# One-pass products for mixer B's bias and mask, seven more key blocks loaded in the prompt attention, another order of pages, and the top-k marking in parts

## The chip, the core and the metric

The kernel runs on one core of a Trainium2 chip. The metric is the device time of one execution in microseconds, the median of several runs. Smaller is better.

## What is computed

One layer of a hybrid decoder, for a prompt of 512 tokens and for 8 decoding sequences of 4 new tokens each (32 decode rows, 544 tokens together), in float32. Only the part between the projection and the output product is touched by the change.

Ahead of it stand a SwiGLU (1024 to 2816 to 1024), a layer norm and one combined projection. Behind it stand the output product `w_out`, a second SwiGLU, two layer norms and a gate. In between are two attentions:

- Mixer A has 12 heads of 64. A decode row attends to a window of 2048 cached rows of its sequence in three dilated patterns. The kernel reads, per sequence, 7 blocks of 128 cached rows, keys and values: 56 key blocks and 56 value blocks in all, each 128 x 768 floats (384 KB).
- Mixer B has 4 query heads and one shared key/value head. An indexer scores all 2048 + 4 positions of a sequence, the best 256 of each decode row are kept (`lax.top_k`), and the softmax runs over these. Its cache lies in pages of 128 rows behind a page table: 8 x 16 = 128 pages.

Both add a bias `rel_bias[bucket(distance), head]` from 32 buckets.

```python
score = indexer_scores(qi, wi, ki_all)
score = jnp.where(jnp.arange(total)[None, None, :] <= pos_q[None, :, None], score, -jnp.inf)
_, idx = lax.top_k(score, k_sel)                                   # k_sel = 256
logits = jnp.einsum('bthd,btkd->bthk', q, kg) + bias_b[t5_bucket(dist)]
p = jax.nn.softmax(logits, axis=-1)
```

Besides, the whole cache window of mixer A is copied to an output, shifted by four rows; those copies run as DMAs beside the matrix stages and not in the part that the change touches.

## The kernel before

The program is written by hand for each engine: every engine has its own list of instructions, and they meet only at semaphores, named by strings (`S["ka_t"]` and so on). The order of each list is the order of the work.

The matrix stages (`ffn1`, projection, `w_out`, `ffn2`, gate) split each float32 weight and activation into a rounded high part and a rest (type fp32r, which TensorE multiplies in one pass) and multiply three products of them. The products of the attention are mostly plain float32.

The stages around the change, in the order of time:

- **Prompt attention** (some 640 to 719 us of the profiled span). TensorE, ScalarE and VectorE work through 32 steps of scores, exponentials, transposes and values. SyncE issues, ahead of it, three key blocks of the decode attention into the first three slots of the ring `cache_a_ring` (`load_keys`, L509), then the one-hot table `onehots_b` and the constants `topk_consts`, and waits for the last prompt transposes (`pt_ps`) before it loads more. `decode_queries` (L1331) on VectorE builds the decode queries in between, at the eleventh step.
- **Key stage** (some 720 to 832 us). For each of 56 key blocks TensorE transposes six 128 x 128 tiles (L2034), ScalarE copies them out of PSUM in two instructions (L956, L957), and TensorE scores the block ahead of it against the queries (12 products, L2017). Fourteen blocks make one pair of sequences; behind each pair VectorE adds the bias, keeps the logits and their minimum (L1477, L1481; it waits for `ka_sc`), and ScalarE takes the exponential (`exp_a`, called in its list behind the copies of blocks 18, 32 and 46, and later for the last pair). A key block is loaded into one of five slots, so the load of block n waits until block n-5 is transposed (`ka_t`).
- The pages of mixer B (keys and values, 64 KB each, in runs of 256 bytes) are loaded into `kv_b_pages` in the same stage by two queues: the even ones by SyncE, between its key loads (at most five pages to four key blocks), the odd ones by GpSimd. For each page the engine first reads the page's number from `page_ids` into a register (`load_kv_page`, L395).
- **Top-k on VectorE** (same stretch). Each decode row's scores lie in four chunks. The loop over the four pairs (a = 0 to 3) does a part of it ahead of each pair's logits: 16 rounds of eight largest at a = 0 (`list_rounds`, L1400), 16 more, the merging and the counting at a = 1, and at a = 2 all 32 marking rounds (`mark_rounds`, L1459), followed by one instruction that turns the marks into a mask of 0 or -1e30 (L1470, `topk_dec_done`). At a = 3 there is nothing ahead of the logits.
- **Value stage** (some 832 to 902 us). 32 steps of 24 products (L2160), seven of each eight on two value blocks from a ring of seven slots; a value load waits until the pair seven blocks before it is used (`va_used`). Into the same steps TensorE puts mixer B: transposes of the page keys (L2049), scores (L2084), per four pages a bias product (one-hots by the bias table, 128 x 512, float32, `bias_b`, L2056) and a mask product (the top-k mask by a selection matrix, `mask_b`, L2067). They add into one PSUM bank. ScalarE copies the transposed page keys to `k_b_t`, which lies where the top-k lists lay, so its first copy waits for `topk_dec_done`. VectorE's list begins with `pt_out(1)`, the copy of the second group of transposed probabilities, for which TensorE waits before its first value product.
- Behind it come `w_out` and the rest.

## Time and profile before

| | |
|---|---|
| median of 3 runs | 1459.36 us (1457.75 to 1460.10) |
| profiled execution, its own time | 1457.22 us |
| its span | 1455.6 us |
| mean granted TensorE clock | 0.984 |
| TensorE matmul busy | 1369.6 us (94%) |
| VectorE busy | 552.5 us (38%) |
| ScalarE busy | 449.8 us (31%) |
| GpSimd busy | 627.3 us (43%) |
| chain that ended last, by engine | PE 82%, DVE 7%, POOL 4%, issue 2%, DMA 2%, ACT 2% |

PE is TensorE, PEld its weight loads, DVE VectorE, ACT ScalarE, POOL GpSimd, SPq the queue of instructions of SyncE. "Busy" is time with an instruction running. The chain follows the work that ended last back to its start.

### The profile page before, as it was taken

The numbers are of one execution on the slowest core, as the hardware profiler recorded it, in microseconds if no ns is written. First come the engines' busy times: TensorE is split into PE (matmuls) and PEld (weight loads), VectorE is DVE, ScalarE is ACT, GpSimd is POOL, SyncE is SP. The second block draws the span as 40 slices with busy tenths as digits, with TensorE's granted clock in tenths as the row PEclk, the third lists the DMA queues.
The fourth block names the chain that finished last, engine by engine and source line by source line (L and its number), as shares of the span: only waits on it lengthen the run. The fifth ranks groups of instructions, "written<-read, shape, count | busy, mean of one in ns | idle before, by whom it ended". The sixth has DMA issues, their size and how long they took to land.

```text
span 1455.6 us, 30734 instructions
## 1 busy us (share of the span) xinstructions
PE 1369.6 (94%) x12059; PEld 1264.5 (87%) x12059; DVE 552.5 (38%) x1340; ACT 449.8 (31%) x833; POOL 627.3 (43%) x431
## 2 busy tenths in 40 slices
PE   6999999999989999999877797989999999999988
PEld 5899999999979978975555565979999999999888
DVE  5222222210242336788899423262222222110454
ACT  2112222211153243348644421163222222111541
POOL 6334433455464655322565004543444443454642
PEclk9999999999999999999999998999999999999999
DMA  6299756766354623432299898444556567664121
GB/s 233 83 255 327 271 188 212 240 231 218 128 194 133 193 75 89 166 98 59 73 281 289 264 313 290 152 142 153 199 200 207 192 209 261 223 218 172 63 72 45
DMA packets 95775, 269.83 MB, mean 185 GB/s; under 512 B 36306, under 2 KB 36691, under 8 KB 95161
## 3 DMA queue, kind: packets, MB, share of 16 engines
q1 hardware_dynamic: 89000, 255.34, 52.0%
q0 software_dynamic: 5632, 10.50, 2.7%
q10 hardware_dynamic: 1040, 2.62, 1.2%
q8 instruction: 66, 1.08, 0.3%
q14 instruction: 37, 0.30, 0.1%
HBM read 259.78 MB, written 109.10 MB: 253 GB/s over the span
## 4 chain that ended last, share of the span: by engine, by line
PE 82%; DVE 7%; POOL 4%; issue 2%; DMA 2%; ACT 2%; SPq 1%; ACTq 0%; POOLq 0%; DVEq 0%
PE bank L1617 22%; PE bank L1621 22%; PE bank L1619 22%; DMA cache_a_ring<-in_cache_a 2%; POOL w_rest L577 2%; DVE idx_scores L1459 2%; PE bank L1665 2%; PE bank L2160 1%; PE bank L1667 1%; PE bank L1666 1%; PE bank L1967 1%; PE bank L1977 1%; PE bank L1989 1%; DVE idx_scores_left L1405 1%; PE bank L2034 1%
## 5 line engine op out<-in xcount | busy, mean ns | idle before, releaser
L577 POOL TENSOR_TENSOR w_rest<-w_raw,w_high 128x1024 fp32r<-128x1024 f32 (+2 forms) x159 | 410.4, 2581 | 596.9 <-ACT w_high L752 596.0
L752 ACT ACTIVATE w_high<-w_raw 128x1024 fp32r<-128x1024 f32 (+2 forms) x159 | 180.2, 1134 | 778.3 <-PE bank L1621 738.7
L1617 PE MATMUL bank<-x_high,w_high 128*128 128x272 f32 x1808 | 378.1, 290 | 13.2 <-POOL x_rest L587 11.9
L1621 PE MATMUL bank<-x_high,w_rest 128*128 128x272 f32 x1808 | 374.6, 289 | 0.0
L1619 PE MATMUL bank<-x_rest,w_high 128*128 128x272 f32 x1808 | 373.3, 288 | 0.0
L1617 PEld LDWEIGHTS bank<-x_high,w_high 128*128 128x128 f32 x1808 | 284.3, 189 | 21.5 <-issue 16.6
L1619 PEld LDWEIGHTS bank<-x_rest,w_high 128*128 128x128 f32 x1808 | 284.7, 189 | 0.0
L1621 PEld LDWEIGHTS bank<-x_high,w_rest 128*128 128x128 f32 x1808 | 282.8, 189 | 0.0
L1059 DVE SCALAR_TENSOR_TENSOR hidden<-silu_gate,bank 128x272 f32<-128x272 f32 x88 | 34.6, 435 | 389.1 <-ACT silu_gate L772 389.1
L1617 PE MATMUL bank<-hidden_high,w_high 128*128 128x272 f32 x616 | 127.7, 288 | 0.0
L1621 PE MATMUL bank<-hidden_high,w_rest 128*128 128x272 f32 x616 | 127.5, 288 | 0.0
L1619 PE MATMUL bank<-hidden_rest,w_high 128*128 128x272 f32 x616 | 127.0, 288 | 0.0
L1617 PEld LDWEIGHTS bank<-hidden_high,w_high 128*128 128x128 f32 x616 | 97.0, 188 | 0.2
L1619 PEld LDWEIGHTS bank<-hidden_rest,w_high 128*128 128x128 f32 x616 | 96.8, 189 | 0.0
L1621 PEld LDWEIGHTS bank<-hidden_high,w_rest 128*128 128x128 f32 x616 | 96.1, 189 | 0.0
L1080 DVE SCALAR_TENSOR_TENSOR y<-y,bank 128x272 f32<-128x272 f32 x42 | 16.5, 434 | 207.5 <-PE bank L1621 179.4
L2034 PE MATMUL bank<-consts_sb,cache_a_ring 128*128 128x128 f32 x336 | 51.4, 292 | 22.9 <-DMA cache_a_ring<-in_cache_a 22.1
L2034 PEld LDWEIGHTS bank<-consts_sb,cache_a_ring 128*128 128x128 f32 x336 | 37.8, 146 | 36.5 <-DMA cache_a_ring<-in_cache_a 30.9
L399 POOL DMA_DIRECT2D kv_b_pages<-in_cache_b x64 | 46.3, 723 | 41.7 <-issue 41.7
L1063 DVE CAST hidden_high<-hidden 128x544 f32 (+1 forms) x44 | 49.1, 1116 | 7.8 <-DVE hidden L1059 3.5
L956 ACT ACTIVATE k_a_t<-bank 128x512 f32<-128x512 f32 x56 | 33.4, 597 | 55.8 <-PE bank L2034 55.8
L719 POOL TENSOR_TENSOR attn_out_rest<-attn_out_t,attn_out_high 128x512 fp32r<-128x512 f32 x8 | 10.5, 1332 | 89.9 <-DVE attn_out_high L1508 89.9
(317 smaller groups left out, 1865.1 us busy)
## 6 DMA issues: line engine op xcount, KB each, us to landing
out_a_sample<-in_cache_a SPq DMA_DIRECT2D x73, 1344.0 KB
w_raw<-in_w_wi SPq DMA_DIRECT2D x88, 512.0 KB, 5.1
cache_a_ring<-in_cache_a SPq DMA_DIRECT2D x112, 384.0 KB, 5.0
w_raw<-in_w_wo SPq DMA_DIRECT2D x32, 704.0 KB, 5.3
w_raw<-in_w_w_in SPq DMA_DIRECT2D x26, 512.0 KB, 3.8
w_raw<-in_w_gate SPq DMA_DIRECT2D x8, 640.0 KB, 3.9
bias_toeplitz<-rev_bias POOLq DMA_DIRECT2D x32, 128.0 KB, 2.7
...
```

Source lines behind the costliest of these rows:

```text
L399: eng.dma_start(KVP[:, :, q, :], cache_b[bass.ds(page, 1), :, 0:2 * HD].rearrange("o p (s n) -> (o p) s n", s=2)).then_inc(kv_in[g // 4 + ...
L577: nc.gpsimd.tensor_tensor(rest_part(u0, i, j)[:, 0:tiles, :], RAW[:, slot, 0:tiles, :], high_part(u0, i, j)[:, 0:tiles, :].bitcast(F32), A ...
L752: nc.scalar.activation(high_part(u0, i, j)[:, 0:tiles, :], RAW[:, slot, 0:tiles, :], ACT.Copy).then_inc(S["hi_ready"], 1)
L956: nc.scalar.activation(KTA[:, n % 2, 0:512], BANK[b0][:, :], ACT.Copy)
L1059: last = v.scalar_tensor_tensor(half(HF, s, n), half(SG, s, n), 0.5, BANK[4 * s + 2 + n][:, 0:HALF], ALU.mult, ALU.mult)
L1063: v.tensor_copy(HH[:, bass.ds(c, 1), :], HF[:, s:s + 1, :]).then_inc(S["hh_done"], 1)
L1459: own.done(v.match_replace(SC[:], TOP[:, 8 * r:8 * r + 8], SC[:], PASSED))
L1617: mm(banks[n][:, 0:HALF], wh, xh[n], start=start, stop=False)
L1619: mm(banks[n][:, 0:HALF], wh, xl[n], start=False, stop=False)
L1621: last = mm(banks[n][:, 0:HALF], wl, xh[n], start=False, stop=stop)
L1665: mm(bank[:, 0:HALF], wh, xh, start=start, stop=False)
L2034: last = tr(BANK[2 * (n % 2) + c // 4][:, 128 * (c % 4):128 * (c % 4) + 128], AR[:, n % KEY_RING, 128 * c:128 * c + 128], IDENT)
```

## The change

It has five parts.

1. Seven more key blocks (3 to 9) get places of their own, `KX_LOW` and `KX_HIGH`, over parts of the projection that are no longer read, and are loaded in the prompt attention: three behind a wait for the prompt's indexer products (`ix_relu`) and the decode indexer's query blocks (`qblocks_done`), four behind the wait for the projection's output DMAs, which moves up. 46 blocks are left that are loaded from the end of the prompt attention on, instead of 53. The ring's turns are counted without the seven.
2. The pages come in another order: first those whose places lie over none of the seven early blocks (36 to 101), then the rest. In SyncE's loop (key blocks 12 to 55) eight pages follow block 12, four follow each of blocks 13 to 16, two follow block 17, and one follows each later block. GpSimd waits once for the ten early blocks to be transposed.
3. The bias table of mixer B is split in VectorE's `decode_queries` into a rounded part and a rest (two instructions), ScalarE rounds the one-hots and the selection matrix in the key stage (five and one instructions, behind the copies of blocks 22, 25, 28, 35, 38 and 23), and the mask is written as fp32r. Each bias product becomes two fp32r products, each mask product one.
4. The marking rounds are done in parts: 12 at a = 2, 18 at a = 3 ahead of the last pair's logits, and the last 2, with the instruction that makes the mask, behind them.
5. The value blocks take the ring's slots in another order, which follows from the count of ring loads.

```diff
 KEY_RING, VALUE_RING = 5, 7
-VALUE_SLOTS = (1, 2, 3, 4, 0, 5, 6)
+VALUE_SLOTS = (4, 0, 1, 2, 3, 5, 6)
+EARLY_RING, EARLY_EXTRA = 3, 7
+EARLY = EARLY_RING + EARLY_EXTRA
+N_RING = 56 - EARLY_EXTRA
+PAGES_FREE = (36, 102)
 N_VALUE_STEPS = 32
+ROUND_AT = (22, 25, 28, 35, 38)
 B_PROBS_FROM, B_VALUES_FROM, B_OUT_STEP = 19, 24, 28
...
         KTA = sb("k_a_t", [128, 2, WIDTH_A], at=split_at + KEY_RING * WIDTH_A * 4)
+        KX_LOW = sb("k_a_early_low", [128, 3, WIDTH_A], at=h_at)
+        KX_HIGH = sb("k_a_early_high", [128, 4, WIDTH_A], at=h_at + C_VA * T * 4)
         KTB = sb("k_b_t", [128, 2, 512], at=e_at + 2208)
...
         SEL_QUERY, RANK = TOPC[:, 0:128], TOPC[:, 128:384]
-        assert raw_at + 19968 + 1536 <= split_at
+        RELB_H = sb("rel_b_high", [128, 128], F32R, at=raw_at + 21504)
+        RELB_L = sb("rel_b_rest", [128, 128], F32R, at=raw_at + 22016)
+        OHR = sb("onehots_b_rounded", [128, 17, 128], F32R, at=raw_at + 11264)
+        SELR = sb("select_query", [128, 128], F32R, at=raw_at + 19968)
+        SCR = sb("idx_mask", [128, CHUNK_COLS + 8], F32R, at=e_at)
+        assert raw_at + 22016 + 512 <= split_at
...
         toe_in = [ctx.enter_context(nc.semaphore(f"toe_in{i}")) for i in range(4)]
+        early_in = [ctx.enter_context(nc.semaphore(f"early_in{i}")) for i in range(EARLY_EXTRA)]
         ar_in = [ctx.enter_context(nc.semaphore(f"ar_in{i}")) for i in range(VALUE_RING)]
...
+        PAGE_ORDER = list(range(PAGES_FREE[0], PAGES_FREE[1])) + list(range(PAGES_FREE[1], 128)) + list(range(PAGES_FREE[0]))
         def load_kv_page(eng, q):
...
-        KEY_LOADS = [len(range(slot, 56, KEY_RING)) if slot < KEY_RING else 0 for slot in range(VALUE_RING)]
+        KEY_LOADS = [len(range(slot, N_RING, KEY_RING)) if slot < KEY_RING else 0 for slot in range(VALUE_RING)]
+        def key_turn(n):
+            return n if n < EARLY_RING else n - EARLY_EXTRA
+        def key_of_turn(r):
+            return r if r < EARLY_RING else r + EARLY_EXTRA
+        def is_extra(n):
+            return EARLY_RING <= n < EARLY
+        def key_block(n):
+            if not is_extra(n):
+                return AR[:, key_turn(n) % KEY_RING, :]
+            e = n - EARLY_RING
+            return KX_LOW[:, e, :] if e < 3 else KX_HIGH[:, e - 3, :]
         def key_landed(n):
-            return ar_in[n % KEY_RING], 16 * (n // KEY_RING + 1)
+            if is_extra(n):
+                return early_in[n - EARLY_RING], 16
+            return ar_in[key_turn(n) % KEY_RING], 16 * (key_turn(n) // KEY_RING + 1)
...
             def load_keys(n):
-                if n >= KEY_RING:
-                    sp.wait_ge(S["ka_t"], n - KEY_RING + 1)
-                sp.dma_start(AR[:, n % KEY_RING, :], cache_rows(n, 0)).then_inc(ar_in[n % KEY_RING], 16)
+                if n >= EARLY and key_turn(n) >= KEY_RING:
+                    sp.wait_ge(S["ka_t"], key_of_turn(key_turn(n) - KEY_RING) + 1)
+                landed, _ = key_landed(n)
+                sp.dma_start(key_block(n), cache_rows(n, 0)).then_inc(landed, 16)
...
                 elif slot < KEY_RING:
-                    sp.wait_ge(S["ka_t"], 56 - (55 - slot) % KEY_RING)
+                    sp.wait_ge(S["ka_t"], key_of_turn(N_RING - 1 - (N_RING - 1 - slot) % KEY_RING) + 1)
                 else:
...
-            for n in range(3):
+            for n in range(EARLY_RING):
+                load_keys(n)
+            sp.wait_ge(S["ix_relu"], 3 * IDX_HEADS)
+            sp.wait_ge(S["qblocks_done"], 1)
+            for n in range(EARLY_RING, EARLY_RING + 3):
                 load_keys(n)
...
             sp.dma_start(TOPC[:], consts[:, 356:740]).then_inc(S["topc_in"], 16)
+            sp.wait_ge(S["proj_out"], 48)
+            for n in range(EARLY_RING + 3, EARLY):
+                load_keys(n)
             sp.wait_ge(S["pt_ps"], 2 * N_STEPS)
-            for n in range(3, KEY_RING):
+            for n in range(EARLY, EARLY + KEY_RING - EARLY_RING):
                 load_keys(n)
-            sp.wait_ge(S["proj_out"], 48)
             sp.wait_ge(S["new_rows_out"], 16 * 2 * DEC_BATCH)
...
             page_at = 0
-            for n in range(KEY_RING, 56):
+            for n in range(EARLY + KEY_RING - EARLY_RING, 56):
                 load_keys(n)
-                while page_at < min(64, (5 * (n - 4) + 3) // 4):
-                    load_kv_page(sp, 2 * page_at)
+                while page_at < (4 * (n - EARLY) if n <= EARLY + 6 else n + 9):
+                    load_kv_page(sp, PAGE_ORDER[2 * page_at])
                     page_at += 1
...
             pool.wait_ge(S["o_sb"], 8)
-            for q in range(1, DEC_BATCH * PAGES, 2):
-                load_kv_page(pool, q)
+            for i in range(1, DEC_BATCH * PAGES, 2):
+                if i == PAGES_FREE[1] - PAGES_FREE[0] + 1:
+                    pool.wait_ge(S["ka_t"], EARLY)
+                load_kv_page(pool, PAGE_ORDER[i])
...
+            def round_onehots(k0, k1):
+                act.wait_ge(S["oh_in"], 16)
+                nc.scalar.activation(OHR[:, k0:k1, :], OHB[:, k0:k1, :], ACT.Copy).then_inc(S["oh_rounded"], 1)
+            def round_selection():
+                act.wait_ge(S["topc_in"], 16)
+                nc.scalar.activation(SELR[:], SEL_QUERY, ACT.Copy).then_inc(S["topc_rounded"], 1)
             for n in range(56):
...
                     exp_a((n - 18) // 14)
+                if n in ROUND_AT:
+                    k0 = 4 * ROUND_AT.index(n)
+                    round_onehots(k0, min(k0 + 4, PAGES + 1))
+                if n == ROUND_AT[0] + 1:
+                    round_selection()
...
                 dve.wait_ge(S["lo_ready"], FIRST["w_out"])
+                relb = RELB[:].rearrange("p b h t -> p (b h t)")
+                own.done(v.tensor_copy(RELB_H[:], relb))
+                v.tensor_tensor(RELB_L[:], relb, RELB_H[:].bitcast(F32), ALU.subtract)
                 v.memset(QA[:], 0.0)
...
                 elif a == 2:
-                    mark_rounds(0, 32)
-                    v.tensor_scalar(SC[:], SC[:], PASSED_LIMIT, NEG, ALU.is_ge, ALU.mult).then_inc(S["topk_dec_done"], 1)
+                    mark_rounds(0, 12)
+                else:
+                    mark_rounds(12, 30)
                 dve.wait_ge(S["ka_sc"], 15 * (a + 1))
...
                                 AX.X, ALU.min).then_inc(S["ka_logits"], 1)
+            mark_rounds(30, 32)
+            v.tensor_scalar(SCR[:], SC[:], PASSED_LIMIT, NEG, ALU.is_ge, ALU.mult).then_inc(S["topk_dec_done"], 1)
...
                         last = tr(BANK[2 * (n % 2) + c // 4][:, 128 * (c % 4):128 * (c % 4) + 128],
-                                  AR[:, n % KEY_RING, 128 * c:128 * c + 128], IDENT)
+                                  key_block(n)[:, 128 * c:128 * c + 128], IDENT)
                     last.then_inc(S["ka_t"], 1)
...
-            relb = RELB[:].rearrange("p b h t -> p (b h t)")
             def bias_b(j):
...
                 if j == 0:
-                    pe.wait_ge(S["oh_in"], 16)
+                    pe.wait_ge(S["oh_rounded"], len(ROUND_AT))
                     pe.wait_ge(S["ka_logits"], 4)
...
                     pe.wait_ge(S["b_kept"], j)
-                mm(BANK[7][:, 0:nk], relb, OHB[:].rearrange("p k n -> p (k n)")[:, 512 * j:512 * j + nk],
-                   start=True, stop=False, skip_group_check=True)
+                onehots_j = OHR[:].rearrange("p k n -> p (k n)")[:, 512 * j:512 * j + nk]
+                mm(BANK[7][:, 0:nk], RELB_H[:], onehots_j, start=True, stop=False, skip_group_check=True)
+                mm(BANK[7][:, 0:nk], RELB_L[:], onehots_j, start=False, stop=False, skip_group_check=True)
...
                     pe.wait_ge(S["topk_dec_done"], 1)
-                    pe.wait_ge(S["topc_in"], 16)
+                    pe.wait_ge(S["topc_rounded"], 1)
                 at = CHUNK_AT[min(j, 3)]
                 c0 = 0 if j < 4 else CHUNK
-                mm(BANK[7][:, 0:nk], SEL_QUERY[at:at + 32, :], SC[at:at + 32, c0:c0 + nk], start=False, stop=True,
+                mm(BANK[7][:, 0:nk], SELR[at:at + 32, :], SCR[at:at + 32, c0:c0 + nk], start=False, stop=True,
                    skip_group_check=True).then_inc(S["b_logits"], 1)
...
             def scores_b(g):
```

## Rows read from the trace of the kernel before

**Rows 1.** The page, part 2: GB/s that the DMA engines moved, 40 slices of 36.4 us.

```profile
GB/s 233 83 255 327 271 188 212 240 231 218 128 194 133 193 75 89 166 98 59 73 281 289 264 313 290 152 142 153 199 200 207 192 209 261 223 218 172 63 72 45
```

**Rows 2.** Timeline of SyncE, 715 to 840 us. Columns: start, duration, engine, line, operation, tiles.

```profile
720.90 0.57 SPq L512 DMA_DIRECT2D cache_a_ring<-in_cache_a  x1
...
760.04 0.47 SPq L512 DMA_DIRECT2D cache_a_ring<-in_cache_a  x1
761.25 0.38 SPq L399 DMA_DIRECT2D kv_b_pages<-in_cache_b  x1
761.67 0.47 SPq L512 DMA_DIRECT2D cache_a_ring<-in_cache_a  x1
...
773.50 1.52 SPq L399 DMA_DIRECT2D kv_b_pages<-in_cache_b  x2
...
824.81 0.47 SPq L512 DMA_DIRECT2D cache_a_ring<-in_cache_a  x1
...
826.45 11.80 SPq L522 DMA_DIRECT2D cache_a_ring<-in_cache_a  x11
```

**Rows 3.** DMA in three stretches: 780 to 800, 800 to 826, 880 to 896 us.

```profile
DMA packets 5370, 5.95 MB, mean 298 GB/s; under 512 B 3792, under 2 KB 3792, under 8 KB 5366
...
DMA packets 6476, 6.34 MB, mean 244 GB/s; under 512 B 4786, under 2 KB 4786, under 8 KB 6473
...
DMA packets 2013, 5.52 MB, mean 345 GB/s; under 512 B 228, under 2 KB 228, under 8 KB 2010
```

**Rows 4.** Busy time in 730 to 740 us: PE, PEld, DVE, ACT, POOL, clock, DMA share, GB/s.

```profile
730.00:740.00 10.00, 7.96 (x80) 5.77 (x78) 9.58 (x19) 3.89 (x10) 6.13 (x9) 0.83 1.02 309
```

**Rows 5.** Source view of the page loads L399 on GpSimd.

```profile
L399 POOL DMA_DIRECT2D kv_b_pages<-in_cache_b x64: 722/722/747, 721.3 to 798.0; - x64
```

**Rows 6.** Source view of the key loads L512: issue to landing, us, min/median/max.

```profile
DMA to landing us min/median/max: 3.5/4.8/6.5
```

**Rows 7.** Timeline of VectorE, key stage. In brackets: idle time before, and its releaser.

```profile
747.49 0.69 DVE L1477 CUSTOM_DVE_ANT_0 logits_a<-bank,bias_a 128x512 f32<-128x512 f32 x1 [1.86 <-PE bank L2024]
...
814.94 0.45 DVE L1470 TENSOR_SCALAR idx_scores<-idx_scores 128x552 f32<-128x552 f32 x1
...
831.87 0.69 DVE L1477 CUSTOM_DVE_ANT_0 logits_a<-bank,bias_a 128x512 f32<-128x512 f32 x1 [15.09 <-PE bank L2024]
...
833.26 0.73 DVE L1488 COPY probs_a_t<-bank 128x384 f32<-128x384 f32 x2
```

**Rows 8.** Source view of the marking rounds L1459 on VectorE.

```profile
L1459 DVE MATCH_REPLACE8 idx_scores<-topk_lists,idx_scores x32: 716/718/720, 788.5 to 814.2; 128x552 f32<-128x552 f32 x32
```

**Rows 9.** Timeline of TensorE, end of the key stage and the value stage.

```profile
818.78 0.92 PE L2017 MATMUL bank<-k_a_t,q_a_blocks 128*32 128x128 f32 x12 [2.76 <-ACT k_a_t L957]
...
829.11 0.88 PE L2034 MATMUL bank<-consts_sb,cache_a_ring 128*128 128x128 f32 x6
...
831.32 0.46 PE L2024 MATMUL bank<-k_a_new_t,q_a_blocks 128*32 128x32 f32 x15
...
834.10 0.86 PE L2160 MATMUL bank<-cache_a_ring,probs_a_t 128*32 128x128 f32 x24 [0.86 <-issue]
...
836.27 1.12 PE L2064 MATMUL bank<-onehots_b,rel_b 128*128 128x512 f32 x2
837.32 0.43 PE L2084 MATMUL bank<-k_b_t,q_b_blocks 128*32 128x128 f32 x8
...
843.35 1.12 PE L2075 MATMUL bank<-idx_scores,topk_consts 32*128 32x512 f32 x2
...
899.90 0.86 PE L2160 MATMUL bank<-cache_a_ring,probs_a_t 128*32 128x128 f32 x24 [2.94 <-DMA cache_a_ring<-in_cache_a]
```

**Rows 10.** Busy time, columns as in rows 4, value stage and first matrix stage.

```profile
834.10:875.00 40.90, 39.96 (x669) 26.21 (x669) 9.39 (x27) 11.45 (x20) 0.00 (x0) 1.00 0.92 314
100.00:200.00 100.00, 100.00 (x801) 100.00 (x800) 21.23 (x32) 22.60 (x33) 40.58 (x17) 1.00 0.81 282
```

**Rows 11.** Timeline of VectorE in `decode_queries`.

```profile
662.13 0.26 DVE L1336 COPY k_a_new_t<-proj 128x192 f32<-128x192 f32 x1
```

2 lines of the change are left out of this document (1 added, 1 removed).

## The prediction

> **What bounds the kernel now.** I read the page first, then the decode attention's stretch queue by queue, since everything the change touches lies there. The page's slices [rows 1] show some 280 to 310 GB/s in the slices from about 728 us on, and only 59 to 98 GB/s in three slices of the prompt attention just ahead: DMA time is free before 720 us and scarce behind it.
>
> The key stage (720 to 832 us) is paced by SyncE, not by TensorE. One key load and one page load take 1.63 us of its list (760.04 to 761.67, [rows 2]); of this a page is 0.38 us of issue and 0.75 us of reading its number, and two pages in a row take 1.52 us in all, so one more page is 1.14 us. Four keys and five pages are 3 x 1.63 + 2.77 = 7.66 us, or 248 GB/s of SyncE's own traffic (1.90 MB in that time). Behind 800 us, when GpSimd's pages have stopped [rows 5], the DMAs moved 244 GB/s [rows 3]: what SyncE asked for. Ahead of it GpSimd adds a page per 1.22 us (64 from 721.3 to 798.0, 54 GB/s), together 302 asked, and 298 moved in 780 to 800 us [rows 3], 309 in 730 to 740 us [rows 4]. So SyncE's list is the bound nearly everywhere, and the mixed traffic that was asked for got through.
>
> VectorE runs beside it without idling, but for 1.86 us ahead of the first pair's logits [rows 7]: ranking, merging, 32 marks. That made the third pair's logits late, TensorE stood for 2.76 us at 816 to 818.78 [rows 9], and then worked off the full ring without a break until 831.8. The last key load was issued at 824.81 [rows 2], and the last scores ended at 831.78 [rows 9], 6.97 us later. An undisturbed last block would take the landing (4.8 us, [rows 6]) and 829.11 to 831.78 = 2.67 us on TensorE, 7.5 us: the stall cost nothing that the last load did not cost anyway.
>
> The value stage is TensorE's in its first part (39.96 us busy of 40.90 in 834.1 to 875, at 314 GB/s [rows 10]) and the loads' in its last (345 GB/s in 880 to 896 us [rows 3], the last step at 899.90 waiting 2.94 us for its block [rows 9]).
>
> **The change, part by part.** Times are those of the profiled execution, 1457.22 us, which lies 2.14 us under the median of 1459.36; I subtract from both alike.
>
> *Key stream.* The loop begins at 720.90 as before [rows 2] (blocks 10 and 11 take the place of 3 and 4 just ahead). Blocks 12 to 16 carry 24 pages: 24 x 1.14 + 5 x 0.49 = 29.8 us, plus 0.6 us that I allow for the first page number, so block 17 is issued at 751.3; with its two pages (2.77) block 18 is at 754.1. TensorE meanwhile has ten blocks in memory and is in no hurry. From there each key costs 1.63 us: 37 steps, block 55 at 814.4. That is the fast end. In 754 to 798 us it asks for (393 + 65.5 KB) / 1.63 us = 281, plus GpSimd's 54: 335 GB/s, which no mixed stretch shows. If the mix gets 305 (between 298 and 309, [rows 3, 4]), SyncE's part is 251, a key 1.83 us, 24 keys until 798 and 13 more at 1.63: block 55 at 819.2. If the rest stays at that pace, 823. With five slots and loads of up to 6.5 us [rows 6] a ring turn of 5 x 1.63 = 8.2 us leaves little for a wait. I take 818, nearer to the middle value since 345 GB/s have been moved [rows 3] and 335 is under that. With 6.97 us behind it the last scores end at 825.0 instead of 831.8: **6.8 us** earlier (bounds 1.8 and 10.4).
>
> The Trainium skill ("DMA: Bandwidth & Descriptors", "Why small descriptors are slow (HBM only)") puts an overhead of 27% on a 256-byte descriptor, which is a page's run here. It would make 335 GB/s weigh as 335 + 0.27 x 94 = 360, over the 345 of the pure stretch, and put the key pace at some 1.7 us and block 55 at about 816.5. The rows' own 244 to 309 show no such ceiling reached.
>
> *VectorE.* Ranking ends 1.86 us earlier, since the first pair is scored long before: second logits end at 786.5, 12 marks of 0.83 us (32 from 788.5 to 814.2 give 25.7 / 31 [rows 8]) at 796.5. Third logits need block 41, scored at about 797 + 7 = 804, end 805.5; 18 marks end at 820.5, 4.5 us before the last pair is scored. So the 2.76 us stall goes and VectorE bounds nothing, with 4.5 us to spare; at the fast end the margin is about the same, as both ends move.
>
> Behind the last logits, however, stand now two marks (1.66 us) and the mask instruction (0.45 us, [rows 7]); in VectorE's list they are ahead of `pt_out(1)`, which began at 833.26, right behind the logits [rows 7], and for which TensorE waits with its first value product (834.10, [rows 9]). This wait grows by **2.1 us**, all of it on the path; ScalarE's first `k_b_t` copy waits for the same mask, but is needed only at 837.3. Bounds 2.1 and 3.3: a TensorE that has stood may come back slow. Before, behind its 2.76 us, 12 products took 0.92 us [rows 9], and 730 to 740 us, with waits for blocks, had a granted clock of 0.83 [rows 4], a part of it at 1.2 GHz. I leave this 1.2 us out of the value, as most waits of before passed without it. Net first value product: 834.1 - 6.8 + 2.1 = 829.4.
>
> *Products.* A bias product takes 1.05 us (836.27 to 837.32), a mask product as much (both rows say 1.12, [rows 9]). An fp32r product of 272 columns takes 124.8 ns (801 in 100 us, [rows 10]), one of 512 columns so 235 ns. Bias 1.05 to 0.47, mask 1.05 to 0.235, four times each: 2.3 + 3.3 = 5.6 us less TensorE work in 836 to 871 us (the fifth of each is 32 columns wide and left out). All of it counts only if the blocks come: the stretch would have to move 12.8 MB in 35.3 us, 364 GB/s. At 345 it takes 37.2 us, 3.7 saved; at 330, 38.9, so 2.0. I take **2.8 us** (bounds 0.5 and 5): TensorE's work here shrinks under the loads', and what it still waits for then is the ring.
>
> *Costs elsewhere.* The two instructions on the bias table (128 x 128; a copy of 128 x 192 took 0.26 us, [rows 11], so with their waits 0.3 to 0.7) lie in VectorE's list of the prompt attention, which VectorE nearly fills: **0.5 us** lost. Seven blocks, 2.75 MB, join the prompt attention's DMAs, 8 to 9 us of DMA time at 310 GB/s in a stretch at 59 to 98 [rows 1]; the bias rows loaded by GpSimd there are wanted two head pairs later, so 0 (at worst 1). ScalarE's six roundings (some 0.6 us each, by the length of a 128 x 512 copy) lie in slack, as TensorE there waits for blocks: 0, at worst 0.6. New page order, GpSimd's wait for ten blocks (true by 735 us, reached at about 760), semaphore changes: 0. The waits that SyncE passes ahead of the early loads (`ix_relu`, `qblocks_done`, `proj_out`) are over by 640 us; behind them stand only `onehots_b` and the constants, wanted after 745.
>
> Sum: -6.8 + 2.1 - 2.8 + 0.5 = **-7.0 us**. 1457.2 - 7.0 = 1450.2 for the profiled execution, 1452.4 for the median.
>
> **Rivals.**
> A. *Everything gets through.* Block 55 at 814.4, the value blocks at 345 GB/s: -10.4 + 2.1 - 4 + 0.3 = -12, 1447.4. For it: 345 is measured. Against: no mixed stretch over 309.
> B. *The value stage keeps the end.* Its loads can't start sooner than slots come free, and value blocks were asked for from 826.45 on while TensorE still scored; afterwards TensorE is one block behind the loads, the slots free up late, and the 2.1 us fall on an empty queue. Then the stage is longer by 2 us, the products save 0.5, and with a key stream at 821 the sum is -3.8 + 2.1 + 2 - 0.5 + 0.5 = +0.3 to -2, about 1458.5.
> C. *Slower: the page burst starves the DMAs.* In 721 to 754 us SyncE moves five keys and 26 pages, some 165 GB/s with GpSimd's. Left for the time from 754.1 on are 38 keys, 38 pages of SyncE's and 35 of GpSimd's: 19.7 MB. At 244 GB/s, the rate of the last 26 us [rows 3], the last block lands at 834.9, is scored at 837.5, and the sum is +5.8 + 2.1 - 2.8 + 0.5 = +5.6: 1465. It decides from a mean under 263 GB/s, where landing passes 829. Against: 244 was what was asked, and 298 and 309 were moved.
> D. *TensorE's clock.* With 5 us between blocks of 1.4 us work in 735 to 755 us it will fall to 1.2 GHz there, as in [rows 4]; that stretch has slack. If it stays low into the dense end and again behind the longer wait for `pt_out(1)`, it costs 2 to 3 us: 1455. "TensorE: Matmul & The Clock Gate" of the Trainium skill ("Why this matters for your kernels") warns of long idle gaps between bursts; the trace agrees only in [rows 4] and at 818.78 [rows 9].
>
> **How the numbers follow.** Forecast with D's part as its upper edge (-3.5 to -10.5): 0.62. A: 0.14. B: 0.17. C: 0.05. That it does nothing visible for other reasons: 0.02. A measurement can tell 0.2%, 2.9 us. Faster by more: forecast, A and a third of B, 0.81. Same: most of B and the rest, 0.14. Slower: C, 0.05. The range holds A's value and most of B's: 1447 to 1458.5, with C and B's end left out.
>
> **What would show it.** Right: SyncE's last key load near 818, last key score near 825, first value product 4.4 us behind it and not 2.35, no ScalarE wait at block 46, bias pair near 0.5 us and mask near 0.25, TensorE waiting for value blocks already before 875. Wrong: key loads spaced 2 us behind 760 (the bandwidth ceiling, C), a prompt attention that ends after 720 by more than 0.5 us, or a value stage longer than the 65.8 us from first product to last block.

## The result and the profile after

The changed kernel takes 1456.31 us (median of 18 runs) beside 1459.89 us for the kernel before (18 runs of the same session): ratio 0.9975, 95% interval 0.9964 to 0.9986, so about 3.6 us (2 to 5) faster. The forecast was 7.0 us. The sign was right, and the median lies inside the stated range, but the size was half of what was forecast. One run, of e10 below, took 2547.45 us where its others took 1449 to 1456, and is left out of its ratio.

The profiled execution of after took 1457.13 us (span 1455.4 us, mean clock 0.976), that of before 1457.22 us (1455.6 us, 0.984): one profile of each shows no gain, since before's happened to lie 2.7 us under its median and after's 0.8 us over it. So I cut each profile at six marks (first score product of the prompt attention; first transpose of the key stage; last key load; end of the last score; first value product; last `out_a` scaling), and took a second profile of both kernels (runs e8 and e12 below).

Three marks of before are its rows in [rows 2, 9]. The other three stand here, with its wait at `decode_queries` between the first two (start us, duration us, engine, line, operation, out and in; in brackets idle time before it and what ended it):

```profile
640.83 4.32 PE L1967 MATMUL bank<-proj 64*128 64x128 f32 x16 [1.30 <-DVE k_b_high_half L1329]
...
665.54 1.31 PE L1967 MATMUL bank<-proj 64*128 64x256 f32 x4 [1.33 <-DVE small L1382]
...
719.99 1.53 PE L2034 MATMUL bank<-consts_sb,cache_a_ring 128*128 128x128 f32 x12 [0.79 <-DVE attn_out_t L1366]
...
902.06 0.62 DVE L1516 TENSOR_SCALAR out_a<-bank,small 128x384 f32<-128x384 f32 x1 [4.22 <-PE bank L2160]
```

The same first two marks of after, on TensorE; its others are in the rows further below:

```profile
641.28 2.88 PE L2033 MATMUL bank<-proj 64*128 64x128 f32 x16 [1.30 <-DVE k_b_high_half L1389]
...
724.70 1.53 PE L2100 MATMUL bank<-consts_sb,cache_a_ring 128*128 128x128 f32 x12 [0.80 <-DVE attn_out_t L1429]
```

| us | before, twice | after, twice | moved (means) | forecast |
|---|---|---|---|---|
| prompt attention | 79.16, 80.61 | 83.42, 83.03 | +3.3 | +0.5 |
| key stage to the last key load | 104.82, 104.72 | 102.10, 101.22 | -3.1 | -6.8 with the next |
| last key load to last score | 6.97, 7.24 | 6.89, 6.69 | -0.3 | |
| last score to first value product | 2.32, 2.31 | 4.43, 4.44 | +2.1 | +2.1 |
| value stage to the last scaling | 67.96, 68.60 | 63.93, 62.64 | -5.0 | -2.8 |
| sum | | | -3.0 | -7.0 |

The sum of the parts, -3.0, fits the -3.6 of the medians. One term was met, two came out worse and one better.

The timeline of VectorE, of the changed kernel, at its waits in the prompt attention and behind it:

```profile
655.25 0.28 DVE L1445 CUSTOM_DVE_ANT_0 logits<-bank,bias_toeplitz 128x128 f32<-128x128 f32 x1
657.36 0.29 DVE L1445 CUSTOM_DVE_ANT_0 logits<-bank,bias_toeplitz 128x128 f32<-128x128 f32 x1 [1.82 <-PE bank L2043]
...
662.94 1.34 DVE L1397 MEMSET q_a_blocks<- 128x1536 f32 x1 [0.27 <-issue]
...
810.61 0.69 DVE L1541 CUSTOM_DVE_ANT_0 logits_a<-bank,bias_a 128x512 f32<-128x512 f32 x1 [9.71 <-PE bank L2090]
...
833.88 0.69 DVE L1541 CUSTOM_DVE_ANT_0 logits_a<-bank,bias_a 128x512 f32<-128x512 f32 x1 [6.97 <-PE bank L2090]
...
835.28 0.08 DVE L1522 MATCH_VALUE_LOAD idx_scores<-topk_lists,idx_scores 128x8 f32 x1
...
902.05 0.62 DVE L1582 TENSOR_SCALAR out_a<-bank,small 128x384 f32<-128x384 f32 x1 [3.69 <-PE bank L2225]
```

VectorE stands 1.82 us in a stage that it nearly fills. The row names TensorE, but the transposes L2043 had long been done; what came last was a DMA (in e8, the second profile of the same kernel, this wait is 1.30 us and put down to `bias_toeplitz<-rev_bias`). `decode_queries` begins its memset at 662.94. Lower down, VectorE waits 9.71 and 6.97 us ahead of the third and the last logits: it bounds nothing there, as forecast, and the two marks begin at 835.28, behind the last logits.

The DMA view, 640 to 662 us, of the changed kernel (out and in, queue, count, size, median us from issue to landing):

```profile
bias_toeplitz<-rev_bias POOLq DMA_DIRECT2D x8, 128.0 KB, 6.0
```

In before the same eight loads landed in 2.7 us, and the windows view showed (from:to, length, busy us of PE, PEld, DVE, ACT and POOL with counts, then granted clock, DMA share, GB/s):

```profile
bias_toeplitz<-rev_bias POOLq DMA_DIRECT2D x8, 128.0 KB, 2.7
...
640.00:660.00 20.00, 18.96 (x146) 11.91 (x148) 17.49 (x77) 17.53 (x57) 4.42 (x8) 0.91 0.53 176
```

TensorE's timeline and the windows of the changed kernel, with the same columns:

```profile
667.85 1.83 PE L2033 MATMUL bank<-proj 64*128 64x256 f32 x4 [3.32 <-DVE small L1445]
669.76 1.51 PE L2043 MATMUL bank<-consts_sb,logits 128*128 128x128 f32 x6
...
640.00:660.00 20.00, 17.59 (x141) 11.28 (x142) 15.99 (x69) 16.48 (x54) 4.43 (x8) 1.00 0.97 314
660.00:670.00 10.00, 6.59 (x51) 3.77 (x48) 9.43 (x52) 5.37 (x19) 1.30 (x3) 0.91 0.02 7
670.00:680.00 10.00, 10.00 (x72) 6.41 (x71) 6.86 (x29) 7.26 (x24) 1.94 (x4) 0.75 0.19 53
...
770.00:790.00 20.00, 17.07 (x238) 12.40 (x239) 18.65 (x69) 12.21 (x28) 11.55 (x17) 0.99 1.04 318
...
800.00:810.00 10.00, 8.43 (x120) 6.09 (x122) 0.87 (x3) 5.16 (x14) 2.16 (x3) 1.00 1.04 326
810.00:820.00 10.00, 8.46 (x134) 6.15 (x124) 9.05 (x27) 6.03 (x15) 0.00 (x0) 1.00 0.86 244
...
838.10:843.10 5.00, 4.97 (x65) 3.28 (x66) 0.00 (x0) 0.60 (x1) 0.00 (x0) 0.66 0.64 177
...
868.10:878.10 10.00, 9.18 (x197) 7.03 (x193) 3.59 (x10) 3.69 (x5) 0.89 (x1) 1.00 1.00 381
```

The seven early blocks fill the DMAs in 640 to 660 us: share 0.97 at 314 GB/s, where before moved 176 at 0.53. TensorE then waits 3.32 us at `decode_queries` (1.33 in before) and comes back at a lower granted clock, 0.91 and then 0.75. In 770 to 790 and 800 to 810 us the mixed traffic runs at 318 and 326 GB/s, over the 309 seen before; in 810 to 820, when GpSimd has no pages left, at 244 [as rows 3]. Behind the longer wait at 838 the first 5 us have a granted clock of 0.66.

SyncE's timeline (L549 loads keys, L414 pages):

```profile
725.60 0.37 SPq L549 DMA_DIRECT2D cache_a_ring<-in_cache_a  x1
726.98 9.32 SPq L414 DMA_DIRECT2D kv_b_pages<-in_cache_b  x8
736.34 0.47 SPq L549 DMA_DIRECT2D cache_a_ring<-in_cache_a  x1
737.55 4.57 SPq L414 DMA_DIRECT2D kv_b_pages<-in_cache_b  x4
742.16 0.60 SPq L549 DMA_DIRECT2D cache_a_ring<-in_cache_a  x1
...
761.58 0.55 SPq L549 DMA_DIRECT2D cache_a_ring<-in_cache_a  x1
...
826.80 0.47 SPq L549 DMA_DIRECT2D cache_a_ring<-in_cache_a  x1
```

Block 12 is issued at 725.60, block 13 only at 736.34 behind eight pages, block 18 at 761.58, block 55 at 826.80. TensorE around the end of the key stage:

```profile
833.23 0.46 PE L2090 MATMUL bank<-k_a_new_t,q_a_blocks 128*32 128x32 f32 x15
...
838.12 0.88 PE L2225 MATMUL bank<-cache_a_ring,probs_a_t 128*32 128x128 f32 x24 [2.98 <-issue]
...
839.98 1.51 PE L2225 MATMUL bank<-cache_a_ring,probs_a_t 128*32 128x128 f32 x24
...
848.47 0.49 PE L2140 MATMUL bank<-idx_mask,select_query 32*128 32x512 f32 x1
848.89 0.66 PE L2115 MATMUL bank<-consts_sb,kv_b_pages 128*128 128x128 f32 x4
...
850.34 0.50 PE L2129 MATMUL bank<-onehots_b_rounded,rel_b_high 128*128 128x512 f32 x1
850.68 0.40 PE L2130 MATMUL bank<-onehots_b_rounded,rel_b_rest 128*128 128x512 f32 x1
851.01 0.42 PE L2149 MATMUL bank<-k_b_t,q_b_blocks 128*32 128x128 f32 x8
```

The last score ends at 833.69, the first value product begins 4.43 us later. A bias pair takes 850.34 to 851.01, 0.67 us, and a mask product 0.42 us to the next start; both took 1.05 us before [rows 9].

### The profile page after: what moved, and what is told of

It reads as the page before. It is cut to its first block, busy times and chain, and to the rows that moved or that the text cites. A ratio compares the mean times of both kernels' runs of the same rounds, so it can differ in the third digit from the quotient of the medians.

```text
span 1455.4 us, 30735 instructions
## 1 busy us (share of the span) xinstructions
PE 1370.8 (94%) x12054; PEld 1268.2 (87%) x12054; DVE 553.1 (38%) x1342; ACT 452.3 (31%) x839; POOL 626.8 (43%) x431
## 4 chain that ended last, share of the span: by engine, by line
PE 80%; DMA 5%; POOL 4%; DVE 3%; issue 3%; SPq 3%; ACT 2%; ACTq 0%; DVEq 0%; POOLq 0%
PE bank L1683 22%; PE bank L1687 22%; PE bank L1685 21%; DMA cache_a_ring<-in_cache_a 4%; POOL w_rest L620 2%; PE bank L2225 2%; PE bank L1731 1%; PE bank L1732 1%; PE bank L1733 1%; PE bank L2043 1%; SPq L414 1%; SPq L413 1%; PE bank L2033 1%; PE bank L2055 1%; POOL x_rest L630 1%
## 5 line engine op out<-in xcount | busy, mean ns | idle before, releaser
L2100 PE MATMUL bank<-consts_sb,cache_a_ring 128*128 128x128 f32 x294 | 46.0, 297 | 22.9 <-DMA cache_a_ring<-in_cache_a 21.2
L2100 PEld LDWEIGHTS bank<-consts_sb,cache_a_ring 128*128 128x128 f32 x294 | 33.8, 149 | 35.3 <-DMA cache_a_ring<-in_cache_a 32.5
L414 POOL DMA_DIRECT2D kv_b_pages<-in_cache_b x64 | 46.2, 721 | 41.7 <-issue 41.7
```

The source lines that it names most:

```text
L414: eng.dma_start(KVP[:, :, q, :], cache_b[bass.ds(page, 1), :, 0:2 * HD].rearrange("o p (s n) -> (o p) s n", s=2)).then_inc(kv_in[g // 4 + ...
L2100: last = tr(BANK[2 * (n % 2) + c // 4][:, 128 * (c % 4):128 * (c % 4) + 128], key_block(n)[:, 128 * c:128 * c + 128], IDENT)
```

## Experiments

Each is the changed kernel with the edit shown, unless said otherwise; ratios are to the kernel before, run in the same session on the same chip, with 95% intervals. The median of before was 1459.7 us beside e1 to e4 and e9 to e11, but 1461.78 (7 runs) beside e5 to e7 (another chip), so the ratios make these three up to 2 us better, beside the others, than the medians do. `...` marks lines left out of an edit. Stage lengths are cut at the marks above.

**e1: the early blocks, page order and page schedule undone.**

```
- EARLY_RING, EARLY_EXTRA = 3, 7
+ EARLY_RING, EARLY_EXTRA = 3, 0
...
- PAGE_ORDER = list(range(PAGES_FREE[0], PAGES_FREE[1])) + ...
+ PAGE_ORDER = list(range(128))
...
- while page_at < (4 * (n - EARLY) if n <= EARLY + 6 else n + 9):
+ while page_at < min(64, (5 * (n - 4) + 3) // 4):
```

> The seven early key blocks and the new page order are undone (three early blocks, five pages to four key blocks as before); the one-pass products, the two VectorE instructions for the bias table and the marking in parts stay. Theory (the early loads delay a bias DMA in the prompt attention, VectorE waits 1.8 us for it, and TensorE's longer gap at decode_queries drops its clock): without the early traffic that wait is gone, the prompt attention ends 0.5 us later than before (720.5) and not 4.7; the key stream takes 104 us from its loop's first load as before, last key load near 825.5; first value product 4.4 us behind the last score; value stage 4 us shorter. Sum about 0.5 + 2.1 - 4 = -1.4 us against before, and a profile of about 1456. Rival (the two added VectorE instructions alone make the gap and the clock fall): prompt attention 3 to 4.7 us late here too, sum +1 to +3.

1.0008 (0.9993 to 1.0023). Prompt attention 81.09 us with a wait of 1.80 us at `decode_queries`; key stage 103.57; 4.40 to the first value product; value stage 66.88. The prompt attention lies between the two theories (0.5 to 1.9 us over the two profiles of before), and the total of 1.2 us over before lies with the rival's. Without the early blocks nothing is gained: what the one-pass products give (1.1 to 1.7 us in this profile's value stage) is eaten by the two VectorE instructions and the later marks.

**e2: the seven early blocks issued one by one over the prompt attention** (649.6 to 700.8 us).

```
+ for n in range(EARLY_RING, EARLY):
+     sp.wait_ge(S["pt_ps"], 8 + 7 * (n - EARLY_RING))
+     load_keys(n)
```

> Changed kernel, but the seven early key blocks are issued one at a time, behind 8, 15, 22 ... 50 prompt transposes, instead of seven in a row at 640 to 647 us. Theory (DMA traffic delays the bias rows): VectorE no longer waits 1.8 us for them at 655 us, TensorE's gap at decode_queries is 1.9 us instead of 3.3, no stretch at a granted clock of 0.75, decode attention starts at about 720.5 instead of 724.7; all else shifts, so 4 us less than the changed kernel in the profile, ratio to before about 0.995. Rival (VectorE's two instructions are the cause): start still 723 or later, 0 to 1 us less.

0.9978 (0.9958 to 0.9998). The bias rows land in 2.8 us again, VectorE's wait for them is gone, the wait at `decode_queries` is 1.80 us, and the prompt attention 80.88 us instead of 83.2. So the delay of the bias rows is the early loads' doing. The clock did not follow the theory: in the 10 us behind the wait it is 0.66. The total is not told apart from the changed kernel's, and the expected 0.995 lies outside the interval.

**e3: all 32 marks and the mask instruction ahead of the last logits.**

```
- mark_rounds(12, 30)
+ mark_rounds(12, 32)
+ v.tensor_scalar(SCR[:], SC[:], PASSED_LIMIT, ...)
...
- mark_rounds(30, 32)
- v.tensor_scalar(SCR[:], SC[:], PASSED_LIMIT, ...)
```

> Changed kernel, but all of the last 20 marking rounds and the mask instruction stand ahead of the last pair's logits; nothing behind them. Theory (two marks and the mask are 2.1 us of wait on the path, while VectorE idles 7 us ahead of the last logits): first value product 2.3 us behind the last score as before instead of 4.4, idle of VectorE ahead of the last logits 4.9 us; value stage ends up to 2.1 us earlier, if its loads follow; if the value loads alone set the end, 0 to 1.

0.9966 (0.9950 to 0.9983). The timelines of VectorE and TensorE of this kernel:

```profile
821.37 0.45 DVE L1535 TENSOR_SCALAR idx_mask<-idx_scores 128x552 fp32r<-128x552 f32 x1
...
825.18 0.69 DVE L1542 CUSTOM_DVE_ANT_0 logits_a<-bank,bias_a 128x512 f32<-128x512 f32 x1 [3.36 <-PE bank L2089]
...
827.41 0.86 PE L2224 MATMUL bank<-cache_a_ring,probs_a_t 128*32 128x128 f32 x24 [0.85 <-DVE probs_a_t L1553]
```

VectorE still has 3.36 us to spare with the marks done, and the first value product comes 2.32 us behind the last score, as in before. So 2.1 us of the wait are this instruction order. In the total they are not told apart: the interval overlaps that of the changed kernel, and the value stage of this profile took 67.54 us.

**e4: 16 pages per 11 keys all the way, no burst.**

```
- while page_at < (4 * (n - EARLY) if n <= EARLY + 6 else n + 9):
+ while page_at < (16 * (n - EARLY - 1) + 10) // 11:
```

> Changed kernel, but SyncE's 64 pages are spread evenly (16 to 11 key blocks) instead of 24 behind the first five. Theory (SyncE's list is the bound, so the order of its instructions can't move its end): last key load at 826 to 828 again, but TensorE waits in short pieces, granted clock over 0.9 in 740 to 770 us instead of 0.50; total within 1 us of the changed kernel. Rival (the burst leaves the DMAs idle and the rest is bound by bandwidth): last key load 3 to 6 us earlier and the total as much.

1.0025 (1.0009 to 1.0042), slower than before: neither theory had it. TensorE's timeline:

```profile
791.72 1.08 PE L2083 MATMUL bank<-k_a_t,q_a_blocks 128*32 128x128 f32 x12 [5.25 <-ACT k_a_t L1012]
```

VectorE's second logits, behind the ranking, began at 788.23; ScalarE's `exp_a` stands ahead of the key copies in its list and waits for them, so TensorE stood 5.25 us with the ring full. With this schedule VectorE's ranking is a second bound of the stage: keys that come sooner cannot be used before about 790, and the burst puts SyncE's pages where the keys have this slack. The last key load came at 829.02.

**e5: the bias table's two instructions out of `decode_queries`, to the end of VectorE's prompt attention, ahead of the ranking.**

```
- own.done(v.tensor_copy(RELB_H[:], relb))
- v.tensor_tensor(RELB_L[:], relb, RELB_H[:].bitcast(F32), ALU.subtract)
...
  take_out(7)
+ own.done(v.tensor_copy(RELB_H[:], relb))
+ v.tensor_tensor(RELB_L[:], relb, RELB_H[:].bitcast(F32), ALU.subtract)
```

> Changed kernel, but the two VectorE instructions that split the bias table stand behind the prompt attention's last copy, ahead of the ranking, instead of in decode_queries. The run without early loads was 1.9 us longer in the prompt attention than before, though the two instructions take 0.56 us. Theory (they lengthen TensorE's gap at decode_queries, and its clock drops behind the longer gap): prompt attention (first score product to first cache_a_ring transpose) 79 to 80 us if the bias rows come in time, 80 to 81 with a bias wait, against 79.2 before and 83.4 in the changed kernel's profile; total 1 to 3 us less than the changed kernel. Rival (the 1.9 us are a difference between executions): prompt attention still 81 to 83, total as the changed kernel.

0.9948 (0.9931 to 0.9965). The prompt attention stays at 83.09 us in the profile and the wait at `decode_queries` at 2.70: alone this edit does not bring the stage back, as the bias rows are still late (1.55 us). The ratio is 3.9 us better than the changed kernel's, the median of its 4 runs 2.1 us. The profile (1457.16 us, the slowest of the four) does not explain it, and a part is the slower before beside it.

**e6: SyncE's last twelve pages moved to the end of GpSimd's list.** SyncE keeps 10 of its 22 pages between key blocks 34 and 55.

```
- while page_at < (4 * (n - EARLY) if n <= EARLY + 6 else n + 9):
+ while page_at < (4 * (n - EARLY) if n <= EARLY + 6 else n + 9 if n < 34 else 42 + (5 * (n - 33) + 10) // 11):
...
+ MORE = [PAGE_ORDER[2 * k] for k in range(64 - 12, 64)]
+ for q in MORE:
+     load_kv_page(pool, q, S["kv_more"])
```

> Changed kernel, but SyncE's last 12 pages are loaded by GpSimd, behind its own 64, and between key blocks 34 and 55 SyncE has 10 pages instead of 22. Theory (SyncE's list paces the keys): from block 34 a key costs SyncE 1.0 us instead of 1.65, so the pace goes to TensorE's 1.4 us or to the bandwidth's, last key load 5 to 8 us earlier than in the changed kernel and the total 3 to 7 us less. Rival (bandwidth paces them, since the same bytes are loaded): last key load within 2 us of the changed kernel, total within 1 us.

0.9933 (0.9915 to 0.9952), 6 us under the changed kernel by the ratios and 4.5 by the medians. The windows:

```profile
790.00:800.00 10.00, 8.34 (x108) 5.86 (x107) 9.24 (x23) 6.34 (x15) 5.78 (x8) 1.00 1.04 338
800.00:810.00 10.00, 9.17 (x137) 6.92 (x138) 3.00 (x12) 5.68 (x14) 6.13 (x9) 1.00 1.05 341
810.00:820.00 10.00, 8.89 (x116) 6.25 (x117) 9.59 (x26) 6.17 (x15) 3.98 (x6) 1.00 1.05 335
```

The last key load goes out at 818.61, 95.2 us behind the first transpose instead of 101.7, and the mixed traffic runs at 335 to 341 GB/s. This shows that SyncE's list was the bound of the key loads. The edit makes the DMAs' work lighter too (7481 packets under 512 B in 762 to 815 us, 9330 in after), but in after SyncE waited for slots for only 4.0 of the 73 us from 755 to 828, so it was not the DMAs that held it. It also shows what is next: SyncE now waits 10.8 us for slots in the same 73 us, and the last score comes 8.8 us behind the last load instead of 6.8, so TensorE takes over. Up to the end of the last score the stage is 4 to 5 us shorter than in the two profiles of the changed kernel.

**e7: e2, e3, e5 and e6 together.**

> Changed kernel with four edits together: early loads one at a time, bias table split later, all marks ahead of the last logits, 12 pages moved to GpSimd. Theory: prompt attention at 79 to 80 us, key stream some 90 us, first value product 2.3 us behind the last score; 6 to 10 us less than the changed kernel, 10 to 13 us less than before. If the value loads' bandwidth holds the end, what the key stage gains still counts, as its value loads start earlier; if VectorE's ranking holds it, 4 to 6 us less than the changed kernel.

0.9902 (0.9886 to 0.9919), median 1447.07 us: better than both kernels, 14 us under before, a little more than expected. TensorE's timeline:

```profile
664.22 1.31 PE L2036 MATMUL bank<-proj 64*128 64x256 f32 x4 [1.33 <-DVE small L1446]
...
720.35 1.53 PE L2103 MATMUL bank<-consts_sb,cache_a_ring 128*128 128x128 f32 x12 [0.80 <-DVE attn_out_t L1430]
...
827.94 0.86 PE L2231 MATMUL bank<-cache_a_ring,probs_a_t 128*32 128x128 f32 x24 [0.86 <-issue]
```

Wait at `decode_queries` 1.33 us, prompt attention 80.61, last key load at 815.95, 95.6 us behind the first transpose and not the 90 expected, value stage from 827.94 and 62.47 us long.

**e8: the changed kernel again.**

> The changed kernel once more, for a second profile. Theory (its first profile caught a longer prompt attention than most executions): prompt attention 81 to 82 us and not 83.4, key stream 97 to 99 us from its second load and not 101.2, span about 1452. Rival: both as in the first profile within 0.3 us.

The four lengths are 83.03, 101.22, 4.44 and 62.64 us (the table above), so the rival is nearer, though the prompt attention is 0.4 us off and the value stage 1.3. Not repeated: the clock of 0.66 at the first value products, which is 1.00 here; and the time from the first `w_out` product to the end, 552.7 us against 548.9, in a part that no edit touches. Single profiles carry a few microseconds of that kind.

**e9: the old float32 products in the changed kernel** (no split, no roundings).

```
- mm(BANK[7][:, 0:nk], RELB_H[:], onehots_j, ...)
- mm(BANK[7][:, 0:nk], RELB_L[:], onehots_j, ...)
+ mm(BANK[7][:, 0:nk], RELB[:]..., OHB[:]..., ...)
- mm(BANK[7][:, 0:nk], SELR[at:at + 32, :], SCR[at:at + 32, c0:c0 + nk], ...)
+ mm(BANK[7][:, 0:nk], SEL_QUERY[at:at + 32, :], SC[at:at + 32, c0:c0 + nk], ...)
```

> The changed kernel with the key blocks, pages and marks as changed, but bias and mask by the old float32 products (no bias table split, no rounding of one-hots and selection). Theory 1 (products worth what the value stage showed): the two VectorE instructions go from decode_queries, so the prompt attention is 0.5 to 1.5 us shorter (the bias rows' wait stays), and the value stage from first product to last out_a is back at some 67 to 68 us instead of 62.6 to 63.9, 4 us longer: median about 1459, 2.5 us over the changed kernel. Rival (the loads set the end of the value stage whatever the products take, so the products alone bought nothing): the last step still waits for its block, the stage is not over 65 us, and the median is 1455.5 or lower, as the prompt attention gains.

0.9995 (0.9977 to 1.0013). VectorE's timeline:

```profile
903.04 0.62 DVE L1574 TENSOR_SCALAR out_a<-bank,small 128x384 f32<-128x384 f32 x1 [4.28 <-PE bank L2216]
```

The value stage is 69.09 us from 833.95, as theory 1 had it. With both profiles of before, old products give 68.0 to 69.1 (mean 68.6), the eleven profiles with one-pass products 62.5 to 67.5 (mean 64.8): 3.8 us, with a spread that has to do with when the last blocks land. All the rest of the change, without the products, is worth nothing that the intervals tell. The prompt attention is 81.63 us here with the early blocks alone.

**e10: e2, e3 and e5 together, pages left with SyncE.**

> The changed kernel with the seven early loads issued later in the prompt attention, the bias table split behind the key blocks' marks of the last round, and all marks ahead of the last logits (the kernel of all four edits without the move of twelve pages to GpSimd). Theory (each edit pays for its own term): prompt attention as before's (gap at decode_queries 1.33 us), 79 to 80.6 us; last key issued about 816 to 819; first value product 2.3 us behind the last score: median 1.5 to 3 us over that of all four edits, so ratio to before about 0.992. Rival (SyncE's list alone counts, what is won ahead is given back in the value stage): no better than the changed kernel, 0.9965 to 0.9975.

0.9955 (0.9936 to 0.9974). Wait at `decode_queries` 1.33, prompt attention 80.54, key stage 99.06, 2.31 to the first value product, value stage 66.70. The stages fit the theory, but for a last key load at 819.48, half a microsecond later than its range; the total does not: 0.992 lies outside the interval, and the rival's 0.9965 lies inside. Against e7, whose interval lies wholly below, the ratios leave 7 to 8 us to the twelve pages. The profiles do not bear that out: from the first score product of the prompt attention to the first value product e10 took 188.9 us and e7 188.2, and the other 4.2 us between them lie in the value stage, whose length varies by as much for other reasons (below). So what the pages give once the other three edits are in is not settled; in the key stage e6 shows 4 to 5 us against the changed kernel.

**e11: e1 and e3 together**, so only the products and their preparation.

> The changed kernel with the old key blocks, the old page order and schedule, and all marks ahead of the last logits, so that of the change only the one-pass products and their preparation are left. Theory (products 4 us in the value stage, two instructions in decode_queries cost about 2 us): first value product 2.3 us behind the last score, stage 64 us, prompt attention 81 us: ratio 0.9985, 2 us under before. Rival (the products' gain is real only while the value loads keep up, which they do when the stage starts later): stage 66 to 67 us as in the run with the early blocks undone, ratio 1.000 or over.

0.9981 (0.9963 to 0.9998). Prompt attention 81.11, key stage 105.14, 2.32, value stage 63.44, all as the theory had them: the products gain, the two VectorE instructions take a part back.

**e12: the kernel before, a second profile.**

> The kernel before once more, for a second profile of it. If the prompt attention of 79.2 us, the TensorE gap of 1.33 us with the clock at 1.00 in 660 to 680, and the 67.96 us from first value product to last out_a are properties of the kernel, they come within 0.5 us again; if they vary by 2 us or more from one execution to the next, a part of the 4.3 us lost in the prompt attention and of the 4.0 us won in the value stage is that variation.

The wait at `decode_queries` is 1.33 again and the value stage 68.60 (0.64 more). The prompt attention is 80.61, 1.45 more, with a granted clock of 0.83 in 660 to 670 us where the first profile had 1.00. So up to 1.5 us of the 4.3 seen in the first pair of profiles is such variation.

## Why the forecast missed by half

**Prompt attention: the step that failed first.** Forecast +0.5, measured +3.3 in the two pairs. The forecast had named this sign of being wrong itself: the stage ended at 724.70 and 722.93 us, not by 720.5. All fourteen profiles, by what is done in the stage:

| early blocks at once | bias split there | wait, us | prompt attention, us |
|---|---|---|---|
| no | no (before, e12, e7, e10) | 1.33, four times | 79.16, 80.61, 80.61, 80.54 |
| no | yes (e1, e2, e11) | 1.80, 1.80, 1.79 | 81.09, 80.88, 81.11 |
| yes | no (e5, e9) | 2.70, 2.26 | 83.09, 81.63 |
| yes | yes (after, e8, e3, e4, e6) | 3.32, 2.91, 2.52, 2.42, 3.30 | 83.42, 83.03, 81.57, 81.83, 83.38 |

The last line has a mean of 82.6 us against 80.2 in the first, so the term is +2.4 over all and +1 at the least in any pairing. The split costs about 0.5 us in the wait and 0.3 to 0.8 in the stage (82.6 against 82.4, 81.0 against 80.2); that term was sized well. The price of the early blocks, "wanted two head pairs later, so 0 (at worst 1)", was wrong: by the same means it is 1.6 us with the split (82.6 against 81.0) and 2.1 without it (82.4 against 80.2). The sum treated 2.75 MB as free because the whole stretch moved 59 to 98 GB/s [rows 1]. That is a mean over slices of 36 us; the loads are asked for at once near 640 us, and before's own traffic there is 176 GB/s. Together they fill the DMAs for 20 us, GpSimd's bias rows land in 6.0 instead of 2.7 us (5.3 to 6.5 in the seven profiles with the blocks at once, 2.6 to 2.8 in the other seven), and the deadline was 1.8 us too near.

A second effect comes with it, the granted clock in the first 10 us behind the wait. The windows of before, e12 and after:

```profile
665.54:675.54 10.00, 9.39 (x78) 5.93 (x80) 9.07 (x40) 9.45 (x31) 3.50 (x7) 1.00 0.20 53
...
664.10:674.10 10.00, 9.39 (x66) 5.76 (x66) 7.65 (x32) 8.04 (x25) 2.21 (x4) 0.83 0.19 53
...
667.85:677.85 10.00, 9.92 (x52) 5.91 (x54) 6.82 (x28) 7.28 (x24) 2.22 (x4) 0.66 0.19 53
```

From there to the next wait that all profiles share (0.6 us, 308 products later) the work is the same, so this stretch gives the clock's price. It takes 37.5 us in the three profiles with 1.00 (before, e10, e11), 39.0 to 39.1 in the five with 0.83 (e12, e1, e4, e7, e9) and 39.9 to 40.4 in the six with 0.66 (after, e8, e2, e3, e5, e6). And the wait itself ends 24.5 to 24.7 us behind the start of the stage in the four profiles with neither edit, 25.0 to 25.3 with the split alone, 25.6 to 26.6 with the early blocks. So of the +3.3 in the two pairs 1.7 are the later end of the wait and 1.6 the clock. The clock is the less certain half: it was 0.83 behind a wait of 1.33 us in two profiles of four (e12, e7), and 0.66 in e2 behind 1.80, without the early blocks' delay; but none of the seven profiles with the early blocks at once kept 1.00.

**Key stream: right mechanism, gain half as large; the second step that failed.** Block 55 was forecast at 818 and went out at 826.8. The miss of 8.8 us has three parts: the loop began 4.7 us later (725.60 for 720.90), which is the step above; to block 18 it took 36.0 us instead of 33.2; and 37 keys took 65.2 us instead of 63.9. In the other profiles with the changed schedule (e2, e3, e5, e8, e9, e10) block 18 is 33.8 to 34.8 us behind block 12 and the 37 keys take 63.7 to 66.5, so the forecast's 33.2 was 0.6 to 1.6 short. The price of a page was right in kind, but the burst was reckoned by the best pages in a row: four pages and a key take 5.05 us by it, and 5.2 to 6.1 in this profile (736.34 to 742.16 above is 5.82).

Behind this stands a comparison of unlike things. By the forecast's own prices (0.49 us a key, 1.14 a page) the list of after takes 43 x 0.49 + 63 x 1.14 = 92.9 us from the loop's first key to the last, and was measured at 101.2 and 100.3. The same sum for before is 50 x 0.49 + 63 x 1.14 = 96.3 us, and its rows say 103.9. Both lists take 7.4 to 8.3 us more than their sum. The forecast set a sum with 4.2 us on top against a measured length with 7.6 on top, and so counted 3.4 us that nothing saves. Sum against sum gives 7 x 0.49 = 3.4 us for seven keys fewer, and the loop became 2.7 and 3.6 us shorter. (Its slow bound of 823 is a slip besides: 37 keys at 1.83 us behind 754.1 end at 821.8.)

**Rival C and the ceiling.** C did not come true: from 754 to 829 us after moved 283 GB/s in the mean, against the 263 under which C decides, with 318 and 326 in the windows above, and e6 reached 341. My cautious middle, "if the mix gets 305", was unneeded, though its pace of keys came out nearly right by other waits. By the 27% that the Trainium skill ("DMA: Bandwidth & Descriptors", "Why small descriptors are slow (HBM only)") puts on a 256-byte descriptor, the 318 would weigh 318 + 0.27 x 94 = some 343 GB/s, an estimate. That is under the 381 which after moved in 868.1 to 878.1 us without any pages, so the trace does not speak against the rule. The 381 show that 345 was no ceiling.

**VectorE: as forecast,** with 6.97 us to spare instead of 4.5, since the keys came later. What the forecast did not see is that the ranking can hold up the middle of the stage as well, as it does in e4, whose keys come sooner up to there. That makes the burst of pages cheap.

**The wait for `pt_out(1)`: right,** +2.1 forecast; 4.40 to 4.45 us in all eight profiles with the two marks behind the logits, 2.31 to 2.32 in all six without. Of the clock's 1.2 us, left out of the value, the profiles show: behind the long wait the first 5 us had a granted clock of 0.66 to 0.68 in five of eight (after, e1, e2, e5, e9), behind the short one 1.00 in all six. The 97th value product comes 7.8 us behind the first in e4, e6 and e8 and 9.3 to 9.4 in after, e1, e2 and e5, so the low clock costs 1.5 us where it comes. The Trainium skill's warning of idle gaps between bursts ("TensorE: Matmul & The Clock Gate", "Why this matters for your kernels") agrees with these five; the other three had the same wait and kept the clock. So a part of rival D came true.

**Products: right sign, two errors that cancel in part.** I had 5.6 us less work and let the loads take half of it back. The work is 4 x 0.38 + 4 x 0.63 = 4.0 us less: a one-pass product of 512 columns takes 0.33 us, and 0.42 with a 32-row mask, not 0.235 as scaled from 272 columns. And the loads took little back in the mean, with 354 GB/s (888.1 to 898.1 us) and 381 in after where I had bounded them with 345. The value stage is 3.8 us shorter over all profiles. The 5.0 of the two pairs are more than the products can give; about 1 us of it is luck in which profiles were taken.

So the value stage hid a part of what the two failed steps cost. Of the misses, +2.8 in the prompt attention, +3.4 in the key stream and -2.2 in the value stage make +4.0, beside the 3.4 us by which the median missed. Rivals A and B are out: A by the first two terms, B because the value stage became shorter, not longer.

The spread of 62.5 to 67.5 us in the value stage lies mostly at its end. Six profiles took 62.5 to 63.9 us (after, e4, e6, e7, e8, e11): there the last value load goes out 56.1 to 57.2 us into the stage, the last step begins 3.9 to 4.8 us later, and the granted clock from there on is 1.00 in five of them (0.64 in after). Five took 66.1 to 67.5 (e1, e2, e3, e5, e10): there the same three figures are 57.4 to 59.1 us, 5.1 to 6.5 us and 0.50 to 0.66. No edit goes with the grouping.

What stays open: why the last blocks land late in some executions, why e5's ratio gained more than its profile shows, and what the twelve pages give beside the other three edits.
